# Corner products of block-diagonal gate weights: whole tiles, or parts of the array in pairs

## The chip, the cores and the metric

The kernel runs on one core of a Trainium2 chip. Its time is the device time of one execution, in microseconds (us); the median of three executions stands for the kernel. PE is TensorE's matrix multiply and PEld its weight load, DVE is VectorE, ACT is ScalarE, POOL is GpSimd, SP is SyncE. The profile is that of one more execution.

## The reference, cut to what matters

One step of a streaming encoder layer over 272 prompt tokens (16 of them learned) and 32 sample tokens: a wide input projection, two branches (an RG-LRU and an mLSTM), their merge, and a mixture of experts. The change lies in the two gates of the RG-LRU branch, which multiply the 2560 convolved channels by a block-diagonal matrix of 16 blocks of 160 x 160:

```python
xb = xc.reshape(B, L, N_RNN_BLOCKS, RNN_BLOCK)          # 16 blocks of 160 channels
r = jax.nn.sigmoid((jnp.einsum('blnc,ncd->blnd', xb, a_w).reshape(B, L, D_RNN) + a_b).astype(F32))
i = jax.nn.sigmoid((jnp.einsum('blnc,ncd->blnd', xb, x_w).reshape(B, L, D_RNN) + x_b).astype(F32))
log_a = -LRU_C * r * jax.nn.softplus(-lam.astype(F32))
```

All of it is float32.

## The kernel before, in words

**Products.** The large weights come in chunks of 128 output columns, 1 MB each. SP loads a chunk into a ring of four slots (L573), ACT copies it rounded (`split`, L1068), DVE takes the rest (L1456), and PE multiplies each chunk in the reduced format fp32r in three products, high by high, high by low and low by high (`product`, L670 to L672: 16 steps of three matmuls). ACT or DVE empties the result. PE's work is one list in program order: product n, then whatever small work is due at that n. The loop over n has 104 chunks before the first output projection.

**Gates.** Channels lie on partitions, 128 to a tile, so 2560 channels are 20 tiles; four groups (g) of 5 tiles hold 4 blocks of 160 each. In a group, tile 0 and 32 rows of tile 1 are the first block; the other 96 rows of tile 1 and 64 rows of tile 2 the second; the other 64 of tile 2 and 96 of tile 3 the third; the last 32 of tile 3 and tile 4 the fourth. For each matrix m (0 for `a_w`, 1 for `x_w`) `bd[m][i]` holds the weights of input tile i, 128 rows by 3 x 128 columns (output tiles i - 1, i, i + 1), zero outside the blocks. `TOUCH` lists the pairs of an input tile i and an output tile j that share a block: 13 for a matrix, the 5 diagonal ones and 8 corners. POOL fills `bd` from memory for each group, once the group before is done with that matrix (L2022, L2025).

`gates(g, first, count)` (L721 to L736) computes outputs first to first + count - 1 of a group's ten, j = 0 to 4 for m = 0 and then for m = 1, each into one of four PSUM banks in turn (`bank[4 + s % 4]`) with 2 or 3 matmuls on whole 128 x 128 weight tiles and 307 columns of plain f32 data. It is called for outputs 0 to 3 behind product `RG0[g]`, for 4 to 7 behind the next one, and for 8 and 9 behind the one after (L792 to L798), with `RG0` = 18, 27, 36, 45. A bank is free again when ACT has counted `gate_evac` for it. ACT's `gate_sigmoids` (L1108 to L1118) waits for `gate_mm` of each output and writes the sigmoid to `RT[j]` or `AB[:, j]`; the powers and DVE's product with the data wait for all ten of a group (L1122, L1497).

**Forms of instruction.** The profile writes a matmul's weight tile as rows*columns (128*128). A plain f32 matmul is two instructions on PE and two weight loads; one in fp32r is one of each. Other places with narrow weight tiles are L780 and L782 (48 rows: states of the mLSTM branch), L749 (48 columns: scores), L803 (40 columns, fp32r), L881 (32 columns: router) and L926 (32 rows: first gather of the experts). All of them start at row 0 and column 0 of the array.

Of the kernel before, what the change touches and what calls it, by code (L numbers as in the profile page):

```python
# [35 lines left out]
def build(nc, A, O):  # L36
# [6 lines left out]
    P = 128  # L43
# [8 lines left out]
    NB, RB = A["rg_a_w"].shape[1], A["rg_a_w"].shape[2]  # L52
# [16 lines left out]
    GT = KR // G  # L69
    BG = NB // G  # L70
    PADDED = T + 2 * (CW - 1)
    CONV = PADDED - (CW - 1)
# [29 lines left out]
    with ctx:  # L102
        place = {}

        def sb(name, shape, dt=F32):
            place[name] = (nc.sbuf_base + 31) // 32 * 32
            return ctx.enter_context(nc.sbuf_tensor(name, shape, dt))
# [5 lines left out]
        def sem(name):  # L113
            return ctx.enter_context(nc.semaphore(name))
# [13 lines left out]
        XG = sb("XG", [P, 2 * KR, PADDED])  # L128
# [30 lines left out]
        bd = [[HB[:, i, HV0 + m * 3 * P:HV0 + (m + 1) * 3 * P] for i in range(GT)] for m in range(2)]  # L159
# [35 lines left out]
        bank = [ctx.enter_context(nc.psum_tensor(f"bank{i}", [P, 512], F32)) for i in range(8)]  # L195
# [23 lines left out]
        rows = HBf[:, 0:DM]  # L219
# [75 lines left out]
        for b_ in range(BG):  # L295
            r_ = RB * b_
            while r_ < RB * (b_ + 1):
# [3 lines left out]
        TOUCH = {(i, j) for (b_, _, _, i, _) in PIECES for j in range(GT)  # L301
                 if j * P < RB * (b_ + 1) and (j + 1) * P > RB * b_}
        BDP = len(PIECES)
        VA_ROWS, VB_ROWS, VC_ROWS = 3 * KD + 4 * KR, CW * KR + KR, (CW - 1) * KR + NH
        NVEC, NPAR = 11, 3
        WARM, KEEP = 8, (2, 2, 6)
# [24 lines left out]
        def place_of(t):  # L331

            return t % 8 if N_PR <= t < T_OUT else t % 4
# [16 lines left out]
        bd_loaded = [sem("bd_loaded_a"), sem("bd_loaded_x")]  # L350
        rounds_ready = sem("rounds_ready")
        gate_mm = sem("gate_mm")
# [7 lines left out]
        gate_evac = sem("gate_evac")  # L360
# [290 lines left out]
        def _(pe):  # L651
# [23 lines left out]
            def xh(k):  # L675
                return x_high[:, k, :]
# [13 lines left out]
            for c, n in ((0, P), (1, VB_ROWS), (2, VC_ROWS)):  # L690
                last = pe.transpose(bank[4][:, c * P:c * P + n], vstage[0:n, c, :], ident[0:n, 0:n])
# [11 lines left out]
            for i, (t, n) in enumerate(TT):  # L703
                pe.wait_ge(xn_ready, i + 1)
                for k in range(7):
                    last = pe.transpose(bank[1 + k % 7][:, t:t + n], xntok[0:n, i, k * P:(k + 1) * P], ident[0:n, 0:n])
# [5 lines left out]
            for k in range(KD):  # L712
# [3 lines left out]
                last = pe.matmul(bank[0][:, 0:T], low[0][:, k, :], xh(k), start=False, stop=(k == KD - 1))  # L716
# [4 lines left out]
            def gates(g, first, count):  # L721

                pe.wait_ge(act_evac, (g + 1) * GT)
                pe.wait_ge(conv_done, (g + 1) * GT)
                for u in range(first, first + count):
                    s, m, j = g * 2 * GT + u, u // GT, u % GT
                    if j == 0 or u == first:
                        pe.wait_ge(bd_loaded[m], (g + 1) * (16 * BDP))
                    if s >= 4:  # L730
                        pe.wait_ge(gate_evac, s - 3)
                    src = [i for i in (j - 1, j, j + 1) if (i, j) in TOUCH]
                    for i in src:
                        last = pe.matmul(bank[4 + s % 4][:, 0:CONV], bd[m][i][:, (j - i + 1) * P:(j - i + 2) * P],  # L734
                                         XG[:, g * GT + i, 0:CONV], start=(i == src[0]), stop=(i == src[-1]))
                    last.then_inc(gate_mm, 1)  # L736

            def turn_v(n):

# [45 lines left out]
            for n in range(1, N_PR):  # L785
# [6 lines left out]
                for g in range(G):  # L792
                    if n == RG0[g]:
                        gates(g, 0, 4)
                    if n == RG0[g] + 1:
                        gates(g, 4, 4)
                    if n == RG0[g] + 2:
                        gates(g, 8, 2)  # L798
                if n == N_GIF:
                    pe.wait_ge(wg_rest, 1)  # L800
                    pe.wait_ge(gate_evac, 2 * KR)
                    for k in range(KD):
                        pe.matmul(bank[4][0:40, 0:T], wg_high[:, k, :], xh(k), start=(k == 0), stop=False)  # L803
                        pe.matmul(bank[4][0:40, 0:T], wg_high[:, k, :], xl(k), start=False, stop=False)
                        last = pe.matmul(bank[4][0:40, 0:T], wg_low[:, k, :], xh(k), start=False, stop=(k == KD - 1))
# [18 lines left out]
            for g in range(KD // 4):  # L824
                for j in range(4):
                    n, t = N_PR + 5 * g + j, N_PR + 4 * g + j
                    pe.wait_ge(t_rest, n + 1)
                    bank_free(t)
                    for k in range(KD):
# [5 lines left out]
                        last = pe.matmul(bank[place_of(N_PR + 4 * g + j)][:, 0:U], low[n % 4][:, k, :], yh, start=False, stop=False)  # L835
# [7 lines left out]
                n = N_PR + 5 * g + 4  # L843
                pe.wait_ge(t_rest, n + 1)
                pe.wait_ge(yr_rest, KR)
                for j in range(4):
                    for k in range(KR - KD):
# [4 lines left out]
                        last = pe.matmul(bank[place_of(N_PR + 4 * g + j)][:, 0:U], lo, yh, start=False, stop=(k == KR - KD - 1))  # L852
# [57 lines left out]
            for i, (t, n) in enumerate(UT):  # L910
                for j in range(i + 1):
                    m = UT[j][1]
                    last = pe.matmul(bank[5][0:n, i * NE:(i + 1) * NE], (before if j == i else ones)[0:m, 0:n],
                                     picked[0:m, j, :], start=(j == 0), stop=(j == i))
            last.then_inc(rank_mm, 1)
            for j, (_, m) in enumerate(UT):
                last = pe.matmul(bank[6][:, 0:NE], ones[0:m, :], picked[0:m, j, :], start=(j == 0), stop=(j == 2))
# [6 lines left out]
            for b in range(4):  # L924
                for i, (t, n) in enumerate(UT):
                    last = pe.matmul(bank[4 + b][:, :], oh[0:n, i, :], xntok[0:n, i, b * 4 * P:(b + 1) * 4 * P],  # L926
                                     start=(i == 0), stop=(i == 2))
                last.then_inc(first_rows, 1)
            for b in range(4):
                pe.wait_ge(first_copied, b + 1)  # L930
                for c in range(4):
                    k = 4 * b + c
                    last = pe.transpose(bank[b][:, c * P:(c + 1) * P], rows[:, k * P:(k + 1) * P], ident[:, :])
# [103 lines left out]
        def _(act):  # L1037
# [70 lines left out]
            def gate_sigmoids(g, first, count):  # L1108

                if first == 0:  # L1110

                    act.wait_ge(group_done, g + 1)
                for u in range(first, first + count):
                    s, m, j = g * 2 * GT + u, u // GT, u % GT
                    act.wait_ge(gate_mm, s + 1)
                    b0 = (V_AB, V_XB)[m] + g * GT + j
                    act.activation(RT[j] if m == 0 else AB[:, j, :], bank[4 + s % 4][:, 0:CONV], ACT.Sigmoid,
                                   bias=vec[:, b0:b0 + 1]).then_inc(gate_evac, 1)  # L1118
# [41 lines left out]
            for n in range(1, N_PR):  # L1160
# [4 lines left out]
                for g in range(G):  # L1165
                    if n == RG0[g] + 1:
                        gate_sigmoids(g, 0, 4)
                    if n == RG0[g] + 2:
                        gate_sigmoids(g, 4, 4)
                    if n == RG0[g] + 3:  # L1170
                        gate_sigmoids(g, 8, 2)
                    if n == RG0[g] + 5:
                        gate_powers(g)
                    if n == RG0[g] + 7:
                        gate_roots(g)
# [965 lines left out]
```

## Time and profile before

| | us |
|---|---|
| median of 3 runs | 1880.0 (1879.96 to 1880.83) |
| the profiled execution's own time | 1881.13 |
| its span, from first to last instruction | 1879.6 |

The page gives for each engine its busy time and instructions, and the chain of work that ended last, followed back from the last instruction; its shares are of the span. A timeline row has start, length, engine, line, operation, output and inputs, shape and count; neighbouring instructions of the same line and tiles are merged into one row, and the shape is that of the first. Its bracket is idle time of the engine ahead of it. The length of a single matmul is modelled and runs over into the next one; starts are what to read. The mean granted clock of TensorE over the span is 0.991.

### The profile page before, as it was taken

What the parts mean: (1) busy time and instruction counts of PE and PEld (TensorE: products, weight loads), DVE (VectorE), ACT (ScalarE), POOL (GpSimd) and SP (SyncE); (2) the same over time, 40 slices, a digit from 0 to 9 for tenths busy, and PEclk for the clock granted to TensorE, in tenths of its full rate; (3) what the DMA queues carried; (4) which work ended last, traced back from release to release, by engine and by line L of the source; (5) the groups of instructions that cost most, each with busy time, mean ns of one, the idle gap of its engine ahead of it and who ended that gap; (6) DMA issues with size and microseconds to landing.
All of it is one profiled execution on the core that took longest, in us unless ns stands there. A gap on an engine that the chain in (4) does not pass through costs nothing.

```text
span 1879.6 us, 27896 instructions
## 1 busy us (share of the span) xinstructions
PE 1795.1 (96%) x11547; PEld 1604.0 (85%) x11547; DVE 1198.3 (64%) x1392; ACT 1016.3 (54%) x1027; POOL 189.0 (10%) x201
## 2 busy tenths in 40 slices
PE   6999999999999999999999999999999999889894
PEld 6999999999999999999999999998566666666662
DVE  5764634637655555664344455554799999899994
ACT  5334644644434333554234333433689888888883
POOL 4001011000000000000000000000232132212120
PEclk9999999999999999999999999999999999999997
DMA  8555555645555555555656676547899999999983
GB/s 209 160 158 133 157 139 141 160 112 135 145 148 139 141 150 150 144 139 164 172 161 166 170 210 171 164 135 259 311 417 412 423 416 415 394 405 411 394 351 114
DMA packets 382044, 417.93 MB, mean 222 GB/s; under 512 B 15561, under 2 KB 362533, under 8 KB 366739
## 3 DMA queue, kind: packets, MB, share of 16 engines
q1 hardware_dynamic: 372505, 390.42, 63.1%
q0 software_dynamic: 7472, 17.78, 3.4%
q10 hardware_dynamic: 1968, 8.27, 1.3%
q8 instruction: 78, 1.28, 0.3%
q14 instruction: 21, 0.17, 0.0%
HBM read 406.67 MB, written 17.72 MB: 226 GB/s over the span
## 4 chain that ended last, share of the span: by engine, by line
PE 74%; DVE 9%; DMA 7%; issue 6%; ACT 3%; SPq 0%; DVEq 0%; ACTq 0%; POOLq 0%
PE bank L670 17%; PE bank L672 17%; PE bank L671 17%; DMA ring<-in_w_exp_down 6%; DVE w_low L1875 5%; PE bank L734 3%; PE bank L834 2%; PE bank L833 2%; PE bank L835 2%; PE bank L982 2%; ACT w_high L1296 2%; PE bank L983 2%; PE bank L984 1%; DVE xs L1886 1%; DMA ring<-in_w_exp_up 1%
## 5 line engine op out<-in xcount | busy, mean ns | idle before, releaser
L1456 DVE TENSOR_TENSOR low<-ring,high 128x2048 fp32r<-128x2048 f32 x172 | 394.1, 2292 | 540.5 <-ACT high L1068 540.0
L670 PE MATMUL bank<-x_high,high 128*128 128x288 f32 (+1 forms) x2160 | 651.7, 302 | 0.0
L672 PE MATMUL bank<-x_high,low 128*128 128x288 f32 (+1 forms) x2160 | 642.6, 297 | 0.0
L1068 ACT ACTIVATE high<-ring 128x2048 fp32r<-128x2048 f32 x172 | 329.1, 1913 | 518.2 <-DMA ring<-in_w_in 315.5
L671 PE MATMUL bank<-x_low,high 128*128 128x288 f32 (+1 forms) x1904 | 564.2, 296 | 0.0
L670 PEld LDWEIGHTS bank<-x_high,high 128*128 128x128 f32 x2160 | 406.2, 188 | 4.7 <-issue 2.7
L672 PEld LDWEIGHTS bank<-x_high,low 128*128 128x128 f32 x2160 | 405.8, 188 | 0.0
L671 PEld LDWEIGHTS bank<-x_low,high 128*128 128x128 f32 x1904 | 357.8, 188 | 1.3
L1875 DVE TENSOR_TENSOR w_low<-ring,w_high 128x2048 fp32r<-128x2048 f32 x128 | 287.0, 2283 | 14.7 <-ACT w_high L1296 14.2
L1296 ACT ACTIVATE w_high<-ring 128x2048 fp32r<-128x2048 f32 x128 | 241.6, 1919 | 36.6 <-DMA ring<-in_w_exp_up 19.1
L955 PE MATMUL bank<-w_high,xs 128*128 128x512 f32 x512 | 208.6, 407 | 18.6 <-DVE w_low L1875 11.9
L956 PE MATMUL bank<-w_low,xs 128*128 128x512 f32 x512 | 201.0, 393 | 0.0
L671 PE MATMUL bank<-hb_rounded,high 128*128 128x288 f32 x512 | 150.9, 295 | 0.0
L955 PEld LDWEIGHTS bank<-w_high,xs 128*128 128x128 f32 x512 | 96.1, 188 | 60.8 <-DVE w_low L1875 31.4
L982 PE MATMUL bank<-w_high,hs_high 128*64 128x512 f32 x256 | 101.7, 397 | 20.8 <-DVE hs_low L1897 19.6
L956 PEld LDWEIGHTS bank<-w_low,xs 128*128 128x128 f32 x512 | 96.2, 188 | 18.8
L2077 POOL DMA_INDIRECT x_rows<-HB,sidx x16 | 84.2, 5260 | 237.2 <-DVE HB L1906 190.4
L984 PE MATMUL bank<-w_low,hs_high 128*64 128x512 f32 x256 | 101.0, 394 | 0.0
L983 PE MATMUL bank<-w_high,hs_low 128*64 128x512 f32 x256 | 101.0, 394 | 0.0
L671 PEld LDWEIGHTS bank<-hb_rounded,high 128*128 128x128 f32 x512 | 96.4, 188 | 0.0
L982 PEld LDWEIGHTS bank<-w_high,hs_high 128*64 128x64 f32 x256 | 34.6, 135 | 50.9 <-issue 26.8
L1875 DVE TENSOR_TENSOR w_low<-OG,w_high 128x2048 fp32r<-128x2048 f32 x32 | 72.3, 2281 | 6.0 <-ACT w_high L1296 6.0
(373 smaller groups left out, 2391.8 us busy)
## 6 DMA issues: line engine op xcount, KB each, us to landing
ring<-in_w_in SPq DMA_DIRECT2D x120, 1024.0 KB, 5.7
ring<-in_w_exp_up SPq DMA_DIRECT2D x32, 2048.0 KB, 21.1
ring<-in_w_exp_down SPq DMA_DIRECT2D x30, 2048.0 KB, 18.6
OG<-in_w_exp_gate SPq DMA_DIRECT2D x15, 2048.0 KB, 20.9
XG<-in_w_exp_gate SPq DMA_DIRECT2D x15, 2048.0 KB, 20.3
ring<-in_w_proj_rnn SPq DMA_DIRECT2D x20, 1024.0 KB, 5.9
ring<-in_w_proj_mlstm SPq DMA_DIRECT2D x16, 1024.0 KB, 6.0
ring<-in_w_out SPq DMA_DIRECT2D x16, 1024.0 KB, 6.1
```

Source lines behind the costliest of these rows:

```text
L670: pe.matmul(dst, hi[:, k, :], rhs_high(k), start=(k == 0), stop=False)
L671: pe.matmul(dst, hi[:, k, :], rhs_low(k), start=False, stop=False)
L672: last = pe.matmul(dst, lo[:, k, :], rhs_high(k), start=False, stop=(k == KD - 1))
L955: pe.matmul(dst, xs[:, kk, e, :], w_hi[:, k, :], start=(kk == 0), stop=False)
L956: last = pe.matmul(dst, xs[:, kk, e, :], w_lo[:, k, :], start=False, stop=(kk == KD - 1))
L982: pe.matmul(dst, h_hi, w_hi[:, b, :], start=(k == 0), stop=False)
L983: pe.matmul(dst, h_lo, w_hi[:, b, :], start=False, stop=False)
L984: last = pe.matmul(dst, h_hi, w_lo[:, b, :], start=False, stop=(k == KE - 1))
L1068: act.activation(high[n % 4], raw[n % 4], ACT.Copy).then_inc(t_split, 1)
L1296: act.activation(w_high[(2 * q + c) % 4], half(w_raw[s % SLOTS_W], c), ACT.Copy).then_inc(w_split, 1)
L1456: v.tensor_tensor(low[n % 4], raw[n % 4], high[n % 4].bitcast(F32), ALU.subtract).then_inc(t_rest, 1)
L1875: v.tensor_tensor(half(w_low[s % SLOTS_W], c), half(w_raw[s % SLOTS_W], c), w_high[(2 * q + c) % 4].bitcast(F32), ALU.subtract).then_inc(w ...
```

## The change

The ten outputs of a group are computed in the order 0, 4, 1, 3, 2 for `a_w` and 2, 0, 4, 1, 3 for `x_w`. Outputs 0 and 4, and 1 and 3, are computed as a pair in two banks; output 2 alone. The diagonal products stay whole. A corner product takes only the rows of the input tile that hold data of the block, or only the columns of the output tile that belong to it: rows 0 to 31 and 96 to 127 for outputs 0 and 4; columns 0 to 31 and 96 to 127, then rows 0 to 63 and 64 to 127, for outputs 1 and 3; columns 0 to 63 and 64 to 127 for output 2. Two corners that use disjoint rows or columns are issued one behind the other. A pair waits once for both of its banks, and its semaphore is counted up by two at its end. ACT takes the outputs in the new order. The calls for outputs 0 to 3, 4 to 7 and 8 to 9 stay where they are.

```diff
+        GATE_SEQ = [(0, 0), (0, 4), (0, 1), (0, 3), (0, 2), (1, 2), (1, 0), (1, 4), (1, 1), (1, 3)]
+        assert GT == 5 and RB == 160
...
-                for u in range(first, first + count):
-                    s, m, j = g * 2 * GT + u, u // GT, u % GT
-                    if j == 0 or u == first:
-                        pe.wait_ge(bd_loaded[m], (g + 1) * (16 * BDP))
-                    if s >= 4:
-                        pe.wait_ge(gate_evac, s - 3)
-                    src = [i for i in (j - 1, j, j + 1) if (i, j) in TOUCH]
-                    for i in src:
-                        last = pe.matmul(bank[4 + s % 4][:, 0:CONV], bd[m][i][:, (j - i + 1) * P:(j - i + 2) * P],
-                                         XG[:, g * GT + i, 0:CONV], start=(i == src[0]), stop=(i == src[-1]))
-                    last.then_inc(gate_mm, 1)
+                def touch(u, i, rows=(0, P), cols=(0, P), start=False, stop=False):
+                    m, j = GATE_SEQ[u]
+                    return pe.matmul(bank[4 + (g * 2 * GT + u) % 4][cols[0]:cols[1], 0:CONV],
+                                     bd[m][i][rows[0]:rows[1], (j - i + 1) * P + cols[0]:(j - i + 1) * P + cols[1]],
+                                     XG[rows[0]:rows[1], g * GT + i, 0:CONV], start=start, stop=stop)
+
+                u = first
+                while u < first + count:
+                    m, j = GATE_SEQ[u]
+                    n = 1 if j == 2 else 2
+                    pe.wait_ge(bd_loaded[m], (g + 1) * (16 * BDP))
+                    if g * 2 * GT + u + n > 4:
+                        pe.wait_ge(gate_evac, g * 2 * GT + u + n - 4)
+                    for a in range(n):
+                        touch(u + a, GATE_SEQ[u + a][1], start=True)
+                    if j == 0:
+                        touch(u, 1, rows=(0, 32), stop=True)
+                        touch(u + 1, 3, rows=(96, P), stop=True).then_inc(gate_mm, 2)
+                    elif j == 1:
+                        touch(u, 0, cols=(0, 32))
+                        touch(u + 1, 4, cols=(96, P))
+                        touch(u, 2, rows=(0, 64), stop=True)
+                        touch(u + 1, 2, rows=(64, P), stop=True).then_inc(gate_mm, 2)
+                    else:
+                        touch(u, 1, cols=(0, 64), stop=True)
+                        touch(u, 3, cols=(64, P), stop=True).then_inc(gate_mm, 1)
+                    u += n
...
-                    s, m, j = g * 2 * GT + u, u // GT, u % GT
+                    s, (m, j) = g * 2 * GT + u, GATE_SEQ[u]
                     act.wait_ge(gate_mm, s + 1)
```

## Rows read from the trace of the kernel before

**Rows 1.** The page: engines, and the chain that ended last by engine and line

```profile
PE 1795.1 (96%) x11547; PEld 1604.0 (85%) x11547; DVE 1198.3 (64%) x1392; ACT 1016.3 (54%) x1027; POOL 189.0 (10%) x201
PE 74%; DVE 9%; DMA 7%; issue 6%; ACT 3%; SPq 0%; DVEq 0%; ACTq 0%; POOLq 0%
```

**Rows 2.** Stretches: length, busy us (instructions) of each engine, clock, DMA, GB/s

```profile
150.00:400.00 250.00, 250.00 (x1678) 235.53 (x1677) 121.75 (x177) 129.86 (x167) 25.19 (x48) 1.00 0.53 141
400.00:850.00 450.00, 449.75 (x3160) 430.87 (x3159) 265.67 (x401) 199.75 (x238) 14.10 (x26) 1.00 0.53 144
1300.00:1880.00 580.00, 509.68 (x2368) 358.71 (x2366) 509.81 (x430) 463.39 (x378) 127.07 (x57) 0.97 0.92 370
```

**Rows 3.** The chain in order of time: start us, us, what

```profile
156.04 5.68 PE bank L734 x22
168.39 5.17 PE bank L734 x20
179.91 2.58 PE bank L734 x10
```

**Rows 4.** The gate line's matmuls: duration ns min/median/max, first and last start, forms

```profile
L734 PE MATMUL bank<-XG,HB x208: 419/421/422, 155.9 to 395.0; 128*128 128x307 f32 x104
```

**Rows 5.** Weight loads behind the first gate batch: start us, length us

```profile
161.30 0.19 PEld L670 LDWEIGHTS bank<-x_high,high 128*128 128x128 f32 x1
161.56 0.19 PEld L671 LDWEIGHTS bank<-x_low,high 128*128 128x128 f32 x1
```

**Rows 6.** Timeline of full and 48-row f32 passes, 257 columns

```profile
525.70 0.38 PE L780 MATMUL bank<-HB,XG 128*128 128x257 f32 x1
526.11 0.19 PEld L780 LDWEIGHTS bank<-HB,XG 48*128 48x128 f32 x1
```

**Rows 7.** Timeline of full and 32-row f32 passes, 512 columns

```profile
1323.92 0.19 PEld L926 LDWEIGHTS bank<-XG,AB 128*128 128x128 f32 x1 [0.24 <-issue]
1324.35 0.59 PE L926 MATMUL bank<-XG,AB 128*128 128x512 f32 x1
1324.87 0.18 PEld L926 LDWEIGHTS bank<-XG,AB 32*128 32x128 f32 x1 [0.76 <-issue]
1324.98 0.18 PEld L926 LDWEIGHTS bank<-XG,AB 32*128 32x128 f32 x1
1325.41 0.59 PE L926 MATMUL bank<-XG,AB 32*128 32x512 f32 x1
1326.03 0.19 PEld L926 LDWEIGHTS bank<-XG,AB 128*128 128x128 f32 x1
```

**Rows 8.** Timeline of full and 48-column f32 passes, 144 and 48 data columns

```profile
491.63 0.29 PE L749 MATMUL bank<-HB 128*128 128x144 f32 x1
491.85 0.12 PEld L749 LDWEIGHTS bank<-HB 128*48 128x48 f32 x1
491.89 0.12 PEld L749 LDWEIGHTS bank<-HB 128*48 128x48 f32 x1
491.93 0.21 PE L749 MATMUL bank<-HB 128*48 128x48 f32 x1
492.18 0.19 PEld L671 LDWEIGHTS bank<-x_low,high 128*128 128x128 f32 x1
```

**Rows 9.** Timeline of 32-column f32 weight loads, L881

```profile
1191.46 0.11 PEld L881 LDWEIGHTS bank<-wrt,AB 128*32 128x32 f32 x1
1191.49 0.11 PEld L881 LDWEIGHTS bank<-wrt,AB 128*32 128x32 f32 x1
```

**Rows 10.** Timeline: from a full fp32r product to 40 columns, L803

```profile
448.60 0.30 PE L672 MATMUL bank<-x_high,low 128*128 128x304 f32 x1
448.74 0.30 PE L803 MATMUL bank<-x_high,wg_high 128*40 128x304 f32 x1
```

**Rows 11.** Timeline of ACT behind the first gate batch

```profile
161.76 0.52 ACT L1117 ACTIVATE HB<-bank,vec 128x307 f32<-128x307 f32 x1 [0.53 <-PE bank L734]
162.18 1.91 ACT L1068 ACTIVATE high<-ring 128x2048 fp32r<-128x2048 f32 x1
```

## The prediction

> **What bounds the kernel now.** I read the page first: TensorE is busy for 96% of the span and carries 74% of the chain that ended last [rows 1]. Then the stretches: from 150 to 400 us, in which all the gate products lie, PE is busy for 250.00 of 250.00 us at full granted clock (1.00, the 2.4 GHz level); from 400 to 850 us it lacks 0.25 us; behind 1300 us, in the experts, it is busy for 509.68 of 580 and shares the end with DVE and the DMAs [rows 2]. Last the chain in order of time: through the first group's gates the gate line L734 stands in it with its whole length, 5.68, 5.17 and 2.58 us in batches of 22, 20 and 10 passes [rows 3]; the three other groups repeat this within 0.01 us. So a gate batch that is longer or shorter by x moves everything behind it by x. The experts' loads and conversions are ordered behind PE's products and move along.
>
> The unit is a pass: every plain f32 matmul is two of them, each with its own weight load; 104 matmuls make 208 [rows 4]. A pass takes 5.68 / 22 = 0.258 us [rows 3], all gates 4 x 13.43 = 53.7 us. A weight load begins when the pass ahead of its own begins: the loads behind the gates, for L670 at 161.30 and for L671 at 161.56, are one gate pass apart, the first of them under the last gate pass [rows 5]. So loads run one pass ahead and are hidden, and where the start of a pass can't be read, the load behind it marks it.
>
> **What stays.** 13 matmuls per matrix and group are 13 again: 5 full ones and 8 corners. A corner streams the same 307 columns, and rows show that narrow weights don't shorten a pass: at L926 a full pass of 512 columns takes 0.43 us (1323.92 to 1324.35), a 32-row one 0.43 as well (1324.98 to 1325.41) [rows 7]. By itself a corner saves nothing; only overlap of the two in a pair can. The batches become 20, 20 and 12 passes.
>
> **What is added: changes of the array's shape.** Full to 32 rows: the last full pass starts at 1324.35 and has streamed by 1324.78; the narrow weights begin only at 1324.87, and the load that marks the first narrow pass at 1324.98. That is 0.20 us lost, some 0.09 of emptying and a load of 0.11 that nothing covers. Back: 1325.41 + 0.43 = 1325.84 against 1326.03, 0.19 us [rows 7]. With 48 rows and 257 columns (0.216 us in proportion) the same: 525.70 + 0.216 = 525.92 against 526.11 [rows 6]. I take 0.20 each way.
> Full to few columns: the last full pass of L749 starts at 491.63, its 144 columns take 0.12 us in proportion, so it has streamed by 491.75; the 48-column weights begin at 491.85, the load behind at 491.89: 0.14 us. Back: 491.93 + 0.04 against 492.18, 0.21 us [rows 8]. A 48-column load takes 0.04 us (491.85 to 491.89) and a 32-column one 0.03 [rows 9], so I take 0.12 us to 32 columns, 0.15 to 64 (a load of 0.056 in proportion), 0.205 back.
> From few columns to 64 rows there is no row; the nearest are the ways into a 128-wide load, and I take their 0.20.
> One row speaks against a price for columns: the fp32r product L672 is followed by the 128*40 L803 after 0.14 us, its ordinary spacing [rows 10]. The gates are plain f32, as L749 is, so I take the price. The Trainium skill (TensorEngine Tiling (Array Packing), Key Properties) says that changing the tiling mode drains the engine and changing only the tile does not. The trace agrees with it at L926, L780 and L749 and not at L803; by the rule the sum is the 10.2 us below, by the row of L803 it is 3.8 us less (rival 5).
>
> Per group, in the order of the diff: two 32-row pairs with full passes on both sides, 2 x 0.40; two chains of full, 32 columns, 64 rows, full (or the fp32r product), 2 x (0.12 + 0.20 + 0.20); two 64-column pairs, 2 x (0.15 + 0.205). Sum 2.55 us in 14 changes; four groups: **+10.2 us**.
>
> **What is taken away: overlap in a pair.** Nothing in this trace runs on two parts of the array at once: all narrow tiles sit at row 0 or column 0. So bounds: none, 0, or even a loss, if moving to the other tile empties the array again (0.20 us a row pair, 0.12 or 0.15 a column pair, per group 4 x 0.20 + 2 x 0.12 + 2 x 0.15, 5.4 us in all); and on the other side the second corner wholly beside the first, two passes saved per pair. Between them: instructions reach the array in program order, and the pair is issued as A1 A2 B1 B2. A2 needs A1's part, B2 needs B1's; only B1 can run beside A2. That is three passes instead of four. With loads one ahead, as the rows show [rows 5], B1's weights start with A2, so B1 starts 0.11 us behind A2 (0.03 for 32 columns, 0.056 for 64). Saved per pair: 0.258 - 0.11 = 0.15 us for rows, 0.23 and 0.20 for columns; per group 4 x 0.15 + 2 x 0.23 + 2 x 0.20 = 1.47, in all **-5.9 us**. I take this value: it lies in the middle, and it needs nothing beyond disjoint parts and what the rows show of order and loads.
>
> **Waits and the other engines: nothing.** PE now waits once per pair, for both banks; behind that wait stands every later product. The first batch needs sigmoids of the group before, nine products back. The second needs the four of the first: the first batch has ended by 161.56 [rows 5] and the last of its sigmoids at 162.28 [rows 11], while the second starts at 168.39 [rows 3], a product later. ACT gets the semaphore at the end of a pair, so its last two sigmoids of 0.52 us come together and the conversion of weights behind them, now at 162.18 [rows 11], begins 0.52 us later; ACT is busy for 129.86 of 250 us here [rows 2] and its weights are for a product three places on, some 20 us. Without that cover it would be 0.52 x 12 = 6 us. POOL's reload of the blocks waits for the same fifth and tenth output and is due nine products later. The order 0, 4, 1, 3, 2 costs nothing: no consumer starts before all ten sigmoids.
>
> **Sum.** +10.2 - 5.9 = +4.3 us. The profiled execution took 1881.13 us, its span 1879.6; the median of the runs is 1880.0, 0.06% below. The sum is a difference within the span, so I set it on the median: **1884.3 us**, +0.23%. What a measurement here can tell from no change is about 0.2%, 3.8 us.
>
> **Rivals.**
> 1. B1's weights load before A2 starts, since they belong to another part. Then a pair is three passes flat: -8.3 us, +1.9, 1881.9 us. For it: the load takes 0.11 us and a pass 0.258, so two fit. Against: no load in the rows starts more than one pass ahead. The Trainium skill (TensorE: Matmul & The Clock Gate, Part 3, The mechanism) says that loads are pulled ahead of matmuls in flight when their row groups don't conflict; no run here shows it yet.
> 2. No overlap in f32, the pairs run one after the other: 1890.2 us. For it: no row shows overlap, and the second corner is queued behind A2. If each change of tile empties the array as well: 1895.6 us.
> 3. Overlap for rows alone or columns alone: savings 2.4 to 4.1 or 3.5 to 4.1 us, 1886 to 1888 us. Columns need both streams on all 128 rows, which rows do not.
> 4. Faster: the second corner runs wholly beside the first, a pair costs two passes, 32 x 0.516 = 16.5 us saved, 1873.7 us. It decides from where a pair costs less than 4 - 10.2 / (32 x 0.258) = 2.76 passes. Against it is the order of issue.
> 5. A change to few columns is free, as at L803: 3.8 us less, 1880.5 us with my overlap. Against: the f32 rows of L749 with their gap [rows 8].
> 6. The change does not do what it says: as rival 2, for then the corners only replace full products.
>
> **Chances.** Forecast 0.30 (its own range, 1883 to 1886, lies across the 0.2% bound; I count 0.12 as no change); rival 1 0.20; rivals 2 and 6 0.25 (0.08 of it at 1895.6); rival 3 0.15; rival 4 0.05; rival 5 0.05. So slower 0.18 + 0.25 + 0.15 = 0.58; faster 0.06 with a crumb of rival 1; the same 0.36. The range leaves out rival 4 and the dearest of rival 2: 1880.0 to 1892.0 us.
>
> **What would show it.** In the changed kernel the gate line still has 208 passes, 80 of them full and 32 of each narrow shape. Its batches in the chain should be near 5.55, 5.71 and 3.24 us (14.5 per group, before 13.43). Between a full and a narrow pass the weight loads should stand apart as 1324.35 and 1324.87 do in the rows; within a pair A2 and B1 should start about 0.1 us apart and A1 and A2, B1 and B2 a pass apart. If A2 and B1 start together, rival 1; if all four are a pass apart, rival 2. If the gate batches come out as said and the total does not, the claim that PE's time passes to the end is wrong.

## The result, and the profile after

| | before | after |
|---|---|---|
| median of 6 runs, us | 1880.41 (1879.80 to 1881.32) | 1873.05 (1872.44 to 1874.17) |
| span of the profiled execution, us | 1879.6 | 1872.6 |

The ratio is 0.9961 (95% interval 0.9951 to 0.9971): the change makes the kernel 7.4 us faster. The forecast was 4.3 us slower, and the time lies below its range.

The page of the kernel after shows PE with as many instructions as before [rows 1] and 6.6 us less busy time; the stretches show it as full as before [rows 2]. The columns are those of the rows of before.

```profile
PE 1788.5 (96%) x11547; PEld 1585.2 (85%) x11547; DVE 1198.6 (64%) x1392; ACT 1017.1 (54%) x1027; POOL 193.4 (10%) x201
...
150.00:400.00 250.00, 250.00 (x1727) 223.39 (x1726) 125.74 (x179) 131.75 (x168) 25.23 (x48) 1.00 0.55 145
400.00:850.00 450.00, 449.76 (x3162) 430.88 (x3161) 264.23 (x400) 201.89 (x239) 14.11 (x26) 1.00 0.54 145
```

So the time came out of PE's own work in the stretch of the gates. The gate line is now L730, still 208 passes: 80 full and 32 of each narrow shape (the form counts are of matmuls, each two passes; the line lists four forms, and the 16 matmuls left of the 104 are those of 128*64).

```profile
L730 PE MATMUL bank<-XG,HB x208: 417/422/527, 156.4 to 388.7; 128*128 128x307 f32 x40, 32*128 32x307 f32 x16, 128*32 128x307 f32 x16, 64*128 64x307 f32 x16
```

The weight loads tell the first batch's story in six rows. Timeline of PEld from the first gate load on, neighbouring loads of one line merged as long as no idle time parts them:

```profile
156.31 0.85 PEld L730 LDWEIGHTS bank<-XG,HB 128*128 128x128 f32 x4
157.57 0.30 PEld L730 LDWEIGHTS bank<-XG,HB 32*128 32x128 f32 x4 [0.42 <-issue]
158.28 0.81 PEld L730 LDWEIGHTS bank<-XG,HB 128*128 128x128 f32 x4 [0.42 <-issue]
159.51 0.14 PEld L730 LDWEIGHTS bank<-XG,HB 128*32 128x32 f32 x4 [0.42 <-issue]
160.16 0.30 PEld L730 LDWEIGHTS bank<-XG,HB 64*128 64x128 f32 x4 [0.50 <-issue]
160.87 0.19 PEld L672 LDWEIGHTS bank<-x_high,high 128*128 128x128 f32 x1 [0.42 <-issue]
```

Each row behind the first starts with the emptying that the rows of before showed, and the narrow ones end far too early for the forecast: four full loads stretch over 0.81 us, four narrow ones over 0.14 to 0.30. From the first 32-row load to the next full one are 0.71 us. Of these 0.11 are the first load, which nothing covers, and 0.09 the emptying behind the last pass; 0.51 us are left, and that is two passes of 0.258 us, for four that were issued. The matmuls of that pair, PE's timeline in two narrow windows:

```profile
157.57 0.53 PE L730 MATMUL bank<-XG,HB 32*128 32x307 f32 x2
...
157.93 0.42 PE L730 MATMUL bank<-XG,HB 32*128 32x307 f32 x2
```

```
MMUL  acc_flags=0 row_grp=q0 fp32_mode=LOW_HIGH ... dst=0x2002000 ... 32*128
LDW  fp32_mode=HIGH ... 32*128 row_grp=q0
MMUL  acc_flags=2 row_grp=q0 fp32_mode=LOW_HIGH ... dst=0x2002000 ... 32*128
LDW  fp32_mode=LOW ... 32*128 row_grp=q96
MMUL  acc_flags=0 row_grp=q96 fp32_mode=LOW_HIGH ... dst=0x2002800 ... 32*128
LDW  fp32_mode=HIGH ... 32*128 row_grp=q96
MMUL $S[113]+=2@complete acc_flags=2 row_grp=q96 fp32_mode=LOW_HIGH ... dst=0x2002800 ... 32*128
```

The rows carry no address, so which two passes a row holds is read from this: the second pass on q0 needs the array rows that the first one uses, so the pass that starts with the first is one on q96. The last of the four to start is the one that counts the semaphore, the second on q96, so the early one is the first on q96. It has overtaken a pass that stands ahead of it in the list.

The three batches of a group last 4.54, 4.71 and 2.59 us, from the first gate pass to the load that marks the first pass of the next product, where the chain of before had 5.68, 5.17 and 2.58 [rows 3] with 22, 20 and 10 passes instead of 20, 20 and 12. PE and PEld, their first and last rows:

```profile
156.44 0.42 PE L730 MATMUL bank<-XG,HB 128*128 128x307 f32 x1
160.98 0.19 PEld L673 LDWEIGHTS bank<-x_low,high 128*128 128x128 f32 x1
...
167.66 0.42 PE L730 MATMUL bank<-XG,HB 128*128 128x307 f32 x1
172.37 0.19 PEld L673 LDWEIGHTS bank<-x_low,high 128*128 128x128 f32 x1
...
178.77 0.42 PE L730 MATMUL bank<-XG,HB 128*128 128x307 f32 x1
181.36 0.19 PEld L673 LDWEIGHTS bank<-x_low,high 128*128 128x128 f32 x1
```

That is 11.84 us in place of 13.43, 6.4 us for four groups. The medians differ by 7.4 and the spans by 7.0 us; the rest of up to 1.0 us lies inside the interval (5.5 to 9.2 us of gain) and is not traced to a cause.

### The profile page after: what moved, and what is told of

It is laid out like the page before. It is cut to its first block, busy times and chain, and to the rows that moved or that the text cites. A ratio compares the mean times of both kernels' runs of the same rounds, so it can differ in the third digit from the quotient of the medians.

```text
span 1872.6 us, 27903 instructions
## 1 busy us (share of the span) xinstructions
PE 1788.5 (96%) x11547; PEld 1585.2 (85%) x11547; DVE 1198.6 (64%) x1392; ACT 1017.1 (54%) x1027; POOL 193.4 (10%) x201
## 4 chain that ended last, share of the span: by engine, by line
PE 75%; DVE 9%; DMA 7%; issue 6%; ACT 3%; POOL 1%; SPq 0%; DVEq 0%; POOLq 0%; ACTq 0%
PE bank L672 17%; PE bank L674 17%; PE bank L673 17%; DVE w_low L1893 5%; DMA ring<-in_w_exp_down 4%; PE bank L730 2%; PE bank L851 2%; PE bank L852 2%; PE bank L853 2%; PE bank L1000 2%; PE bank L1002 2%; PE bank L1001 2%; ACT w_high L1314 1%; DMA ring<-in_w_exp_up 1%; DVE xs L1904 1%
## 5 line engine op out<-in xcount | busy, mean ns | idle before, releaser
L2095 POOL DMA_INDIRECT x_rows<-HB,sidx x16 | 89.4, 5589 | 233.0 <-DVE HB L1924 178.0
L852 PE MATMUL bank<-xg_rounded,high 128*128 128x288 f32 x256 | 75.9, 297 | 0.0
L851 PE MATMUL bank<-yr_high,high 128*128 128x288 f32 x256 | 75.8, 296 | 0.0
```

## The experiments

The theory after the result: a pass on a free part of the array starts although passes on another part stand ahead of it in the list; a pair costs two passes, and the shape changes cost what was forecast. The rivals: narrow passes are cheaper in themselves, or the new order and the merged waits give the gain.

**The same part for both corners.** The second corner of three of the four kinds of pair is moved onto the first one's part.

```diff
-                        touch(u + 1, 3, rows=(96, P), stop=True).then_inc(gate_mm, 2)
+                        touch(u + 1, 3, rows=(0, 32), stop=True).then_inc(gate_mm, 2)
...
-                        touch(u + 1, 4, cols=(96, P))
+                        touch(u + 1, 4, cols=(0, 32))
...
-                        touch(u + 1, 2, rows=(64, P), stop=True).then_inc(gate_mm, 2)
+                        touch(u + 1, 2, rows=(0, 64), stop=True).then_inc(gate_mm, 2)
```

> The changed kernel, but in the 32-row, the 32-column and the 64-row pairs the second corner is put on the same rows or columns of the array as the first (0 to 31, 0 to 31, 0 to 63), so it takes other input rows or output columns than it should; the 64-column pairs stay on disjoint parts. Shapes, their changes, passes, waits and order are the same. Theory (the gain is overlap: each pass of the second corner starts beside the same pass of the first because its part is free, a pair costs two passes): 24 pairs a run go back to four passes, 24 x 0.516 = 12.4 us more than the changed kernel, about 1885.4 us, slower than the kernel before. Rival (the gain is elsewhere, in cheaper narrow passes, the new order or the single wait per pair): nothing changes, 1873.

Measured: 1885.61 us, ratio to before 1.0028 (1.0018 to 1.0038). PEld in the same batch:

```profile
157.06 0.81 PEld L730 LDWEIGHTS bank<-XG,HB 32*128 32x128 f32 x4 [0.42 <-issue]
158.29 0.81 PEld L730 LDWEIGHTS bank<-XG,HB 128*128 128x128 f32 x4 [0.42 <-issue]
159.52 0.65 PEld L730 LDWEIGHTS bank<-XG,HB 128*32 128x32 f32 x4 [0.42 <-issue]
160.67 0.81 PEld L730 LDWEIGHTS bank<-XG,HB 64*128 64x128 f32 x4 [0.50 <-issue]
161.90 0.19 PEld L672 LDWEIGHTS bank<-x_high,high 128*128 128x128 f32 x1 [0.42 <-issue]
```

The same shapes, the same brackets, but the narrow loads stretch over 0.65 to 0.81 us where they took 0.14 to 0.30. From 157.06 to 158.29 are 1.23 us, without load and emptying (0.20) 1.03, four passes. The disjoint place is the gain: without it in 24 of the 32 pairs the change makes the kernel slower.

**Whole corners.** The new order, the pairs and the single waits, with every corner on the whole array.

```diff
-                        touch(u, 1, rows=(0, 32), stop=True)
-                        touch(u + 1, 3, rows=(96, P), stop=True).then_inc(gate_mm, 2)
+                        touch(u, 1, stop=True)
+                        touch(u + 1, 3, stop=True).then_inc(gate_mm, 2)
...
```

> The changed kernel with its order 0, 4, 1, 3, 2, its pairs and its waits, but every corner on the whole array as before. Theory (overlap is all the gain, order and waits cost nothing): 1880.4 us as the kernel before, gate batches of 20, 20 and 12 passes at 0.258 us. Rival (order or fewer waits give part of the 7.4 us): between 1873 and 1880, by over 1 us faster than before.

Measured: 1880.13 us against 1880.15, ratio 1.000 (0.9991 to 1.0010). Order and waits neither cost nor give anything that shows; the interval is 0.1% each way.

**Rows alone, columns alone.** In one kernel the column corners are whole again, in the other the row corners.

> The changed kernel with the column corners on the whole array again; only the 32-row and 64-row pairs are partial. Theory (terms add up): per group four row pairs with whole passes on both sides, 4 x 0.40 us of shape changes, less 4 pairs x 0.516: in all +6.4 - 8.3 = -1.9 us against the kernel before, about 1878.4 us. Rival (row pairs give most of the gain, columns little): 1874 or less. If rows did not overlap: 1886.6.

> The changed kernel with the row corners on the whole array again; only the 32-column and 64-column pairs are partial. Theory (terms add up): per group 2 x (0.12 + 0.205) + 2 x (0.15 + 0.205) = 1.36 us of shape changes, less 4 pairs x 0.516: in all +5.4 - 8.3 = -2.9 us against the kernel before, about 1877.4 us. With rows only it does not add up to the changed kernel's -7.4, since there a column pair passes straight into a row pair and saves a change each way. If columns did not overlap: 1885.6.

Measured: rows alone 1877.04 us, ratio 0.9985 (0.9976 to 0.9995), 2.9 us faster than its runs of before (1879.99); columns alone 1877.79, ratio 0.9989 (0.9980 to 0.9999), 2.2 us faster. Both forecast terms (-1.9 and -2.9) lie within the measured intervals; which of the two is worth more can't be told from them. Both kinds of pair overlap: in the first kernel the 32-row pair has 0.71 us from its first load to the next full one (157.69 to 158.40), in the second the 32-column pair has 0.64 (158.91 to 159.55), as in the changed kernel.

**How far ahead.** Two kernels repeat each corner r times and so lengthen the list. In the first, the repeats of the first corner stand ahead of those of the second, with r of 1, 2, 4 and 8 in groups 0 to 3; in the second, groups 0 and 1 list the two corners in turn, with r of 4 and 8, and group 2 has an r of 3 in a row.

```diff
+                    reps = 2 ** g
+
+                    def corner(u, i, last=False, **part):
+                        for r in range(reps):
+                            ins = touch(u, i, stop=last and r == reps - 1, **part)
+                        return ins
...
+                        corner(u, 1, rows=(0, 32), last=True)
+                        corner(u + 1, 3, rows=(96, P), last=True).then_inc(gate_mm, 2)
```

> The changed kernel, but each corner is multiplied and added once in group 0, twice in group 1, four times in group 2 and eight times in group 3, first all of the first corner of a pair, then all of the second (the gates' values are wrong for it). It shows how far ahead in the list a pass may be taken. Theory A (any pass whose part is free may start, however many of the first corner's passes are listed ahead of it): a pair of r repeats costs 2r passes, 8 pairs x 2(r - 1) x 0.258 us more per group than the changed kernel, 45.4 us in all, about 1918 us. Theory B (only the pass behind the next is reached, the last matmul of the first corner and the first of the second overlap): a pair costs 4r - 2 passes, 90.8 us more, about 1964 us. In between: the trace shows from which r on the second corner is late.

Measured: 1965.33 us in one run. That is the number of theory B, but for another reason. The 32-row pairs of two and of four repeats, PEld:

```profile
226.36 0.82 PEld L730 LDWEIGHTS bank<-XG,HB 32*128 32x128 f32 x8 [0.42 <-issue]
227.60 0.56 PEld L730 LDWEIGHTS bank<-XG,HB 128*128 128x128 f32 x3 [0.42 <-issue]
...
299.88 2.99 PEld L730 LDWEIGHTS bank<-XG,HB 32*128 32x128 f32 x16 [0.42 <-issue]
303.29 0.30 PEld L730 LDWEIGHTS bank<-XG,HB 128*128 128x128 f32 x2 [0.42 <-issue]
```

By the yardstick above (from the first narrow load to the next full one, less 0.20, by 0.258): twice is (1.24 - 0.20) / 0.258 = 4.0 passes, complete overlap, where theory B has 6; four times is (3.41 - 0.20) / 0.258 = 12.4, where complete overlap has 8 and no overlap 16. PE in narrow windows shows where the second corner comes in:

```profile
300.77 0.41 PE L730 MATMUL bank<-XG,HB 32*128 32x307 f32 x1
...
301.02 0.53 PE L730 MATMUL bank<-XG,HB 32*128 32x307 f32 x2
```

The first pass begins at 299.99 (0.11 behind its load), so 300.77 is the fourth and alone, and 301.02 is the fifth with another beside it: three more of the first corner's eight were then waiting. With two repeats three are waiting behind the first. The prediction's own pairs have one. With 4r - 4 passes (and some 0.4, as the 0.11 us of the second corner's first load) for r of 4 and 8, the lists cost 8 x (2 + 10.4 + 26.4) x 0.258 = 80 us more than the changed kernel; the run took 92 us more. In this kernel TensorE's clock stood at half in three stretches among the gates, of 3.4, 13.7 and 13.7 us (last section). Half of their 30.7 us, an estimate of what that cost, is 15 us, 3 more than the 12 left over; where those 3 were made up is not traced.

> The changed kernel with repeated corners in another listing (the gates' values are wrong for it): in group 0 four times and in group 1 eight times, the two corners of a pair listed in turn (first, second, first, second); in group 2 three times, all of the first corner and then all of the second; group 3 once. Theory (a pass is started past waiting ones of the other part, but only past about three of them, so the listing decides): in turn, all of the second corner lies beside the first, 8 and 16 passes a pair; three times in a row, the second corner starts beside the third of the first one's six passes, 8 passes a pair instead of 6. Against the changed kernel 8 x (6 + 14 + 6) x 0.258 = 53.7 us more, about 1926.8 us. Rival (long runs on narrow parts lose their overlap whatever the listing): 12 and 28 passes a pair in groups 0 and 1 as with four and eight repeats in a row, 8 x (10 + 26 + 4) x 0.258 = 82.6 us more, about 1956 us.

Measured: 1926.83 us in one run, where the theory had 1926.8 and the rival 1956. The 32-row pair of four repeats listed in turn, and the one of three repeats in a row:

```profile
157.06 1.85 PEld L730 LDWEIGHTS bank<-XG,HB 32*128 32x128 f32 x16 [0.42 <-issue]
159.33 0.81 PEld L730 LDWEIGHTS bank<-XG,HB 128*128 128x128 f32 x4 [0.42 <-issue]
...
337.05 1.96 PEld L730 LDWEIGHTS bank<-XG,HB 32*128 32x128 f32 x12 [0.42 <-issue]
339.42 0.56 PEld L730 LDWEIGHTS bank<-XG,HB 128*128 128x128 f32 x3 [0.42 <-issue]
```

In turn, sixteen passes take (2.27 - 0.20) / 0.258 = 8.0; in a row, twelve take 8.4 where complete overlap has 6. So the overtaking is real and reaches past three waiting passes and no more here, and the listing decides, not the length of the run.

**Fewer changes of shape.** If a change costs 0.12 to 0.2 us and a pair two passes, there is more to be had: first all whole products of a call, then its column corners, then its row corners, each widened to 64 with zero weights.

```diff
-                u = first
-                while u < first + count:
...
+                units = range(first, first + count)
...
+                for u in units:
+                    touch(u, GATE_SEQ[u][1], start=True)
...
+                for u, i, part in columns:
+                    last = touch(u, i, cols=part, stop=GATE_SEQ[u][1] == 2)
+                for u, i, part in lines:
+                    last = touch(u, i, rows=part, stop=True)
+                last.then_inc(gate_mm, count)
```

> The changed kernel with the corners of a call sorted by shape: all whole products of the call first, then its column corners, then its row corners, all 64 wide (the added rows and columns hold zero weights), one wait and one count of the semaphore per call. 9 changes of shape per group in place of 14. Theory (a change costs 0.12 to 0.2 us, a pair two passes): full to 64 columns 0.15, to 64 rows 0.20, to the product 0.20, three times, 1.65 us per group in place of 2.55: 3.6 us less than the changed kernel, about 1869.4 us. Rival (changes of shape are hidden, or the gain needs 32-wide parts): no faster than 1873.

> The grouped kernel once more, unchanged, as the measure for the one by shape on the same chip: 1868 to 1870 us, about 11 us less than before.

Measured: 1868.65 us, ratio 0.9941 (0.9924 to 0.9957), and run again 1868.92, ratio 0.9938 (0.9924 to 0.9951). By the medians that is 4.1 to 4.4 us below the changed kernel, where the theory had 3.6. Its first batch, PEld:

```profile
155.55 1.88 PEld L730 LDWEIGHTS bank<-XG,HB 128*128 128x128 f32 x8
157.85 0.20 PEld L730 LDWEIGHTS bank<-XG,HB 128*64 128x64 f32 x4 [0.42 <-issue]
158.51 0.82 PEld L730 LDWEIGHTS bank<-XG,HB 64*128 64x128 f32 x8 [0.47 <-issue]
159.75 0.19 PEld L672 LDWEIGHTS bank<-x_high,high 128*128 128x128 f32 x1 [0.42 <-issue]
```

Three brackets instead of five, and two row pairs in a row, listed pair by pair, overlap as one does.

**By shape.** The same kernel with the outputs dealt to the calls so that one call has row corners only and one column corners only:

```diff
-        GATE_SEQ = [(0, 0), (0, 4), (0, 1), (0, 3), (0, 2), (1, 2), (1, 0), (1, 4), (1, 1), (1, 3)]
+        GATE_SEQ = [(0, 0), (0, 4), (1, 0), (1, 4), (0, 1), (0, 3), (1, 1), (1, 3), (0, 2), (1, 2)]
...
-                        pool.wait_ge(gate_mm, (2 * g - 1 + m) * GT)
+                        pool.wait_ge(gate_mm, 2 * g * GT)
```

> The grouped kernel (whole products of a call first, then column corners, then row corners, all 64 wide), with the ten outputs dealt to the three calls by the shape of their corners: 0 and 4 of both matrices (rows only), 1 and 3 of both (columns and rows), 2 of both (columns only). POOL reloads both matrices' blocks once all ten outputs are done. 7 changes of shape per group in place of 9. Theory: 0.20 + 0.20, 0.15 + 0.20 + 0.20, 0.15 + 0.205 = 1.31 us per group in place of 1.65, 1.4 us less than the grouped kernel, about 1867.3 us by its median. Rival (POOL's later reload or the later outputs of the first matrix hold PE up, or the remaining changes are already hidden): not below the grouped kernel.

Measured: 1867.56 us (1866.44 to 1867.87), ratio to before 0.9929 (0.9916 to 0.9943); against the median of the grouped kernel that ran beside it (1868.92) it is 1.4 us less, as the two saved changes per group have it. The intervals of the two ratios overlap, but each of its five runs is below all five of the other (1867.88 to 1869.97). It is the fastest kernel of this study, 12.6 us below before and 5.5 below the changed kernel by their medians.

## Why the prediction was wrong, point by point

**What bounds the kernel: held.** PE's stretch is as full as before, and 6.4 us less of gate passes came out as a span 7.0 us shorter.

**What stays: held.** A narrow pass takes 0.258 us; the same-part kernel shows it with four such passes in 1.03 us. 208 passes, batches of 20, 20 and 12.

**The shape changes: held in every kind.** Full to 32 rows: the four whole passes from 156.44 on have streamed by 157.47, and the first narrow one starts at 157.57 + 0.11 = 157.68, 0.21 us later. The batches fit: with two passes a pair, the forecast terms give 20 x 0.258 - 3 x 0.516 + 0.92 = 4.53 us for the first batch, 4.72 for the second and 2.58 for the third; measured 4.54, 4.71 and 2.59. The price from few columns to 64 rows, which had no row, and that of f32 columns against the row of L803 are confirmed in that sum. The row of L803 had no bearing on it: in the compiled program of the kernel before, the weight load of L803 carries no column group, while that of L749's 48-column passes carries one (h0), and a product that stays on the whole array fits the 0.14 us of its row.

```
LDW $S[183]>=1 fp32_mode=HIGH ... 128*40
...
LDW  fp32_mode=LOW ... 128*48 col_grp=h0
```

**The overlap in a pair: failed.** The step said that instructions reach the array in program order, that the pair is issued as A1 A2 B1 B2, and that therefore "only B1 can run beside A2". The list is as said; the order of start is not. B1 starts with A1 and B2 with A2. The saving is 0.516 us a pair in all four kinds, 32 x 0.516 = 16.5 us, where the sum had 5.9. With it the sum is 10.2 - 16.5 = -6.3 us, rival 4's number (1873.7 us; measured 1873.05), to which the forecast had given a chance of 0.05. Its point of decision, a pair below 2.76 passes, was passed with 2.0.

The rows of before could not carry the step: all passes there work on one part, so each had to wait for the one ahead, and program order and order of need look alike. They showed order where nothing else was possible, and the forecast read it as a rule, for passes and for loads. It bounded the term rightly, from 4 passes and a loss to 2, and then took the middle for a reason that no row tested. The Trainium skill (TensorE: Matmul & The Clock Gate, Part 3, The mechanism) says that matmuls start and end strictly in program order and only weight loads are pulled ahead. On the loads the trace agrees: the four loads of a 32-row pair lie within 0.30 us. On the matmuls the measurement decides: in the compiled order a pass of the second corner stands behind a pass that starts 0.36 us after it.

**Waits and the other engines: held**, by the kernel with whole corners (ratio 1.000).

**Rivals 2 and 3** fall with the two kernels of rows and columns alone (the columns of rival 3 add up to 3.4 us, not 3.5), rival 5 with the second batch's 4.71 us, rival 6 with the same-part kernel. Rival 1 had the loads right and the passes wrong.

## What to carry to other kernels

Small products on disjoint rows or columns of the array run beside each other even if each is two f32 passes and they stand one behind the other in the list, as long as few passes wait in between (three did here); list long ones in turn. As passes can overtake, the last in the list need not be the last to start: here the pass that counts the semaphore started within 0.01 us behind its neighbour in all 24 counts. A change of shape in f32 cost 0.12 to 0.21 us, so sort the work by shape: here 7 changes per group in place of 14 were worth 5.5 us by the medians, beside the 7.4 us of the pairs as first placed. And where a trace holds no case of two independent pieces of work, its order is no evidence that such pieces keep it: take the bounds, and let the chances show that the middle is only the middle.

## What was not expected of the hardware

A pass of the second corner started past three waiting passes of the first and not past more: complete overlap with three waiting (r = 2), and with more it began when three were left (r = 3 and 4). Whether passes or the loads between them set this is open.

TensorE's granted clock fell to half, the 1.2 GHz level, in the kernel whose repeats stand in a row, each time while 32-row passes ran one at a time: at 330.0 us with four repeats, for 3.4 us, and at 394.8 and 449.5 us with eight, for 13.7 us each. It rose again under products, and once, at 408.5 us, under 32-column passes. It stayed at 2.4 GHz in the kernel that ran eight repeats in pairs. The stretches, first of the kernel with repeats in a row:

```profile
330.00:333.40 3.40, 3.40 (x14) 2.97 (x13) 0.10 (x1) 2.72 (x3) 0.00 (x0) 0.50 0.00 0
...
395.00:400.00 5.00, 5.00 (x15) 3.65 (x14) 0.00 (x0) 0.00 (x0) 0.00 (x0) 0.50 0.22 52
...
450.00:455.00 5.00, 5.00 (x15) 3.53 (x13) 0.00 (x0) 0.00 (x0) 0.00 (x0) 0.50 0.00 0
```

and of the one with the corners in turn, over its 32-row pairs:

```profile
240.00:245.00 5.00, 5.00 (x36) 3.15 (x34) 1.64 (x1) 1.36 (x2) 0.00 (x0) 1.00 0.71 193
```

PE is busy for the whole length of each of them; what it did before the clock fell was 32-row passes one by one. The gates of the changed kernel kept 1.00 from 150 to 400 us.
